# Mixers: filling products behind the first turned group, V ended and copied by chunks, the heads' averages in other banks

### Which function is being tuned?

```python
z = rmsnorm(h, attn_norm[l])
q, k, v, f_logit, xc, b_gate, c_gate = jnp.split(z @ w_in[l], split_at, axis=-1)
...
s = jnp.einsum('bhqd,bkhd->bhqk', qi, k, preferred_element_type=jnp.float32) * scale
s = s + ci[..., None] - cum[:, :, None, :]
s = jnp.where(pos[None, :] <= pi[:, None], s, -jnp.inf)
p = jax.nn.softmax(s, axis=-1)
return jnp.einsum('bhqk,bkhd->bqhd', p.astype(v.dtype), v)
...
conv = short_gated_conv(xc, b_gate, c_gate, conv_w[l])
mixed = jnp.concatenate([attn, conv.astype(attn.dtype)], axis=-1)
mixed = rmsnorm(mixed.reshape(bsz, L, N_MIX_GROUPS, HEAD_DIM), ...)
h = h + mixed @ w_out[l]
```

### Which lines change?

It has five parts. V's last six passes are made chunk by chunk (three chunks of 348 tokens, one bank each), and ScalarE copies each chunk as it ends; TensorE turns the tiles of the first two chunks before it waits for the third. At step 0, two of the eight filling passes are moved from ahead of the first scores to behind them. In later steps whose probabilities are turned in two or more groups, and where the filling product isn't a projection's first, no filling pass stands between scores and turning any more, and three stand behind the first group instead of two. VectorE's split of the fifth weight block stands behind the first maximum instead of ahead of it. The heads' averages go into the banks `po` and `pt`, now one tensor, and the next pair's K no longer waits for the logarithm.

```diff
+def project_by_chunk(nc, c, outs, wh, wl, cols, turn):
+    project(nc, c, outs, wh, wl, cols, b=turn)
+    return [project(nc, c, [out], wh, wl, [col], a=turn) for out, col in zip(outs, cols)]
...
-        pt = c.ps(ctx, "a_pt", [P, BANK])
-        po = c.ps(ctx, "a_po", [P, BANK])
+        po_pt = c.ps(ctx, "a_po_pt", [P, 2 * BANK])
+        po, pt = po_pt[:, 0:BANK], po_pt[:, BANK:2 * BANK]
...
-                    projected(2)
-
                     act.wait_ge(S["mixed"], i + 1)
-                    nc.scalar.activation(in_chunks(o[:]), by_chunk(pj[:]), ACT.Copy).then_inc(S["v_copied"], 1)
+                    for b in range(3):
+                        if b < 2:
+                            act.wait_ge(S["v_chunks"], i * 2 + (b + 1))
+                        else:
+                            projected(2)
+                        nc.scalar.activation(o[:, b * CH:(b + 1) * CH], pj[:, b * BANK:b * BANK + CH], ACT.Copy
+                                             ).then_inc(S["v_copied"], 1)
...
-                        nc.scalar.activation(tp[1][:, a:b], s3[:, a:b], ACT.Ln, bias=c.eps[:, 0:1]).then_inc(S["o_ln"], 1)
+                        nc.scalar.activation(tp[1][:, a:b], po_pt[:, a:b], ACT.Ln, bias=c.eps[:, 0:1]).then_inc(S["o_ln"], 1)
...
-                    split(4)
                     for s in range(STEPS + 2):
...
+                        if s == 0:
+                            split(4)
...
-                        cuts = [a, b, b, b] if s == 0 else [a, a + ahead, a + 3, b] if n >= 2 else [a, a + 2 * ahead, b, b]
+                        cuts = [a, b - 2, b, b] if s == 0 else [a, a, a + 3, b] if n >= 2 else [a, a + 2 * ahead, b, b]
...
-                    pe.wait_ge(S["o_ln"], i)
                     tile(i, 1)
                     pe.wait_ge(S["q_lo"], i + 1)
-                    tile(i, 2)
-
-                    for name in ("v_copied", "k_lo"):
-                        pe.wait_ge(S[name], i + 1)
+                    pe.wait_ge(S["split_lo"], i * WT + 5)
+                    for b, mm in enumerate(project_by_chunk(nc, c, OUTS[2], wh[0], wl[0], COLS[2], PASSES - 6)):
+                        mm.then_inc(S["v_chunks" if b < 2 else "projected"], 1)
+
+                    pe.wait_ge(S["k_lo"], i + 1)
+                    whole = (2 * CH - META) // P
+                    pe.wait_ge(S["v_copied"], i * 3 + 2)
                     for t in range(NT):
+                        if t == whole:
+                            pe.wait_ge(S["v_copied"], i * 3 + 3)
                         nc.tensor.transpose(s3[:, t * P:(t + 1) * P], o[:, META + t * P:META + (t + 1) * P], c.ident[:])
...
-                        average(tp[0], "averaged", a, b)
+                        average(po_pt, tp[0], "averaged", a, b)
```

More of the change, by code:

```diff
@@ L219, in mixers @@
                  "rden_done", "spread", "meta_kept", "o_scaled", "squared", "averaged", "rooted", "mixed", "cb_in", "taps_in",
-                 "x_copied", "u_done", "gated", "c_squared", "c_averaged", "c_rooted", "c_ln", "o_ln", "masks_made", "blanks_made", "own", "passed")
+                 "x_copied", "u_done", "gated", "c_squared", "c_averaged", "c_rooted", "c_ln", "o_ln", "masks_made", "blanks_made", "v_chunks", "own", "passed")
         S = {n: c.sem("a_" + n) for n in names}
@@ L739, in pair, with average @@
                 def pair(i, final):
-                    def average(sq, done, a=0, b=SEQ):
+                    def average(to, sq, done, a=0, b=SEQ):
                         for at in range(a, b, BANK):
-                            mm = nc.tensor.matmul(s3[:, at:at + BANK], c.blkavg[:], sq[:, at:at + BANK], start=True, stop=True)
+                            mm = nc.tensor.matmul(to[:, at:at + BANK], c.blkavg[:], sq[:, at:at + BANK], start=True, stop=True)
                         mm.then_inc(S[done], 1)
@@ L759, in fill @@
                             if a == 0:
-                                pe.wait_ge(S[("v_copied", "x_copied", "u_done", "gated")[t - 3]], i + 1)
+                                if t == 3:
+                                    pe.wait_ge(S["v_copied"], i * 3 + 3)
+                                else:
+                                    pe.wait_ge(S[("x_copied", "u_done", "gated")[t - 4]], i + 1)
                             tile(i, t, a, b)
-                    pe.wait_ge(S["o_ln"], i)
                     tile(i, 1)
                     pe.wait_ge(S["q_lo"], i + 1)
-                    tile(i, 2)
-                    for name in ("v_copied", "k_lo"):
-                        pe.wait_ge(S[name], i + 1)
+                    pe.wait_ge(S["split_lo"], i * WT + 5)
[4 more added lines that the diff above has]
+                    pe.wait_ge(S["v_copied"], i * 3 + 2)
                     for t in range(NT):
+                        if t == whole:
+                            pe.wait_ge(S["v_copied"], i * 3 + 3)
                         nc.tensor.transpose(s3[:, t * P:(t + 1) * P], o[:, META + t * P:META + (t + 1) * P], c.ident[:])
@@ L843, in pair @@
                             pe.wait_ge(S["c_squared"], i + 1)
-                            average(u, "c_averaged")
+                            average(s3, u, "c_averaged")
                     pe.wait_ge(S["c_ln"], i + 1)
```

### What did one profiled run look like?

One profiled execution on the slowest core, in us unless ns is written; L12 is line 12 of the kernel. 1 busy time (PEld: TensorE's weight loads), 2 busy tenths in 40 slices (PEclk: granted clock), 3 DMA queues, 4 the chain that ended last, 5 costly groups with the idle time before them and its releaser, 6 DMA issues. The chain is left out here.

```text
span 1297.5 us, 17871 instructions
## 1 busy us (share of the span) xinstructions
PE 1187.2 (91%) x6157; PEld 918.1 (71%) x6157; DVE 880.2 (68%) x1117; ACT 738.2 (57%) x882; POOL 81.9 (6%) x135
## 2 busy tenths in 40 slices
PE   5999999999999997699949999999999999999975
PEld 3888788779878885588736667666676666676642
DVE  7345635553563455666668898888988889888836
ACT  7344444443444434522247777777777777777723
POOL 0011011011010000011200000000000000000013
PEclk9999999999999998899969999999999999999988
DMA  6145353345331000574359999999999999999928
GB/s 182 51 114 122 83 129 81 89 118 125 89 90 48 17 18 1 200 312 160 151 209 349 385 397 395 389 390 392 391 403 400 389 389 392 399 399 392 387 78 337
DMA packets 86213, 306.28 MB, mean 236 GB/s; under 512 B 14664, under 2 KB 39240, under 8 KB 61600
## 3 DMA queue, kind: packets, MB, share of 16 engines
q1 hardware_dynamic: 67680, 241.83, 49.2%
q0 software_dynamic: 11328, 38.80, 10.9%
q10 hardware_dynamic: 7168, 25.17, 5.9%
HBM read 254.36 MB, written 51.41 MB: 236 GB/s over the span
## 5 line engine op out<-in xcount | busy, mean ns | idle before, releaser
L1483 DVE TENSOR_TENSOR m_wl<-raw,m_wh 128x2048 fp32r<-128x2048 f32 x192 | 437.1, 2288 | 75.7 <-ACT m_wh L1356 73.3
L1356 ACT ACTIVATE m_wh<-raw 128x2048 fp32r<-128x2048 f32 x192 | 367.8, 1918 | 131.4 <-PE m_py L131 50.7
L129 PE MATMUL m_pg<-m_wh,m_xh 128*96 128x512 f32 x256 | 104.7, 409 | 5.8 <-DVE m_xl L1487 4.6
L143 PE MATMUL a_pj<-zh,a_wh 128*128 128x348 f32 (+1 forms) x416 | 107.5, 355 | 1.0 <-DVE a_wl L495 1.0
L143 PE MATMUL a_pj<-zl,a_wh 128*128 128x348 f32 (+1 forms) x416 | 107.6, 355 | 0.0
L143 PE MATMUL a_pj<-zh,a_wl 128*128 128x348 f32 (+1 forms) x416 | 106.3, 352 | 0.0
L129 PE MATMUL m_py<-m_wh,m_hh 128*96 128x512 f32 x256 | 103.2, 403 | 2.3 <-DVE m_hl L1512 2.3
L129 PE MATMUL m_pu<-m_wh,m_xh 128*96 128x512 f32 x256 | 102.7, 401 | 0.0
L131 PE MATMUL m_pg<-m_wh,m_xl 128*96 128x512 f32 x256 | 102.2, 399 | 0.0
L130 PE MATMUL m_pg<-m_wl,m_xh 128*96 128x512 f32 x256 | 101.6, 397 | 0.0
L130 PE MATMUL m_py<-m_wl,m_hh 128*96 128x512 f32 x256 | 101.6, 397 | 0.0
(11 more groups left out here) (249 smaller groups left out, 2135.8 us busy)
## 6 DMA issues: line engine op xcount, KB each, us to landing
raw<-in_w_gate_dram SPq DMA_DIRECT2D x64, 1024.0 KB, 8.7
raw<-in_w_up_dram SPq DMA_DIRECT2D x64, 1024.0 KB, 8.2
raw<-in_w_down_dram SPq DMA_DIRECT2D x64, 1024.0 KB, 7.6
xrows<-a_kl POOLq DMA_DIRECT2D x51, 256.0 KB, 4.9
a_raw<-in_w_in_dram SPq DMA_DIRECT2D x24, 512.0 KB, 4.0
m_xg<-xrows ACTq DMA_DIRECT2D x32, 384.0 KB, 7.8
yrows<-m_ys ACTq DMA_DIRECT2D x32, 384.0 KB, 6.9
yrows<-a_kl POOLq DMA_DIRECT2D x33, 256.0 KB, 4.9
```

Source lines behind the costliest of these rows:

```text
L129: nc.tensor.matmul(out, xh, wh, start=first, stop=False)
L143: mm = nc.tensor.matmul(out, w[:, k, 0:m], z[:, k, at:at + n], start=n_pass == 0, stop=n_pass == PASSES - 1)
L1356: nc.scalar.activation(wh[s][:], raw[j][:], ACT.Copy).then_inc(S["w_hi"], 1)
L1483: nc.vector.tensor_tensor(wl[s][:], raw[j][:], wh[s][:].bitcast(F32), ALU.subtract).then_inc(S["w_lo"], 1)
```

### How fast was the old version?

| what | value |
|---|---|
| time, median of 3 (lowest to highest) | 1296.68 us (1295.74 to 1297.93) |
| time of the profiled execution | 1299.25 us |
| span of the profile | 1297.5 us |
| TensorE busy over the span | 1187.2 us (91%) |
| VectorE busy | 880.2 us (68%) |
| ScalarE busy | 738.2 us (57%) |
| TensorE busy from 80 to 500 us | about 55 to 56 of each 60 us |
| granted clock from 80 to 500 us | 1.00 |

### What was predicted before the run?

TensorE, busy over 90% of the mixers' time, was taken as the bound. Savings of 4.1 + 3.8 + 2.4 + 10 = 20 us, less 2 us for waits that move, gave 1278 us, range 1271 to 1288.

### Did it help?

Change in run time: -1.7%.

The changed kernel takes 1276.27 us (median; 1274.73 to 1277.55), the kernel before 1297.11 us in the same comparison (1295.74 to 1297.93): a ratio of 0.9834, 95% interval 0.982 to 0.9849, about 21 us less. The spans of the two profiles are 1297.5 and 1274.1 us. TensorE is busy for 1183.7 us of the latter, hardly less than before; its share rises from 91% to 93%. The work is the same, the idle time is shorter.

A forecast was written before the change was run, and what follows sets the result against it.

The forecast's parts named there:

- Bound by TensorE's idle time: Mixers' loop, four head pairs of about 120 us: TensorE bounds them, its work is unchanged, only idle time can be won.
- The 2 us taken off for waits that move elsewhere: Deduction from the 20 us sum of savings, for waits that would reappear at other places.
- V copied by chunks: V's copy: TensorE's 1.2 us wait per pair shrinks, as only the last third follows; about 1.0 us per pair, 4.1 us.
- The next pair's K without the wait for the logarithm: Next pair's K: the 1.27 us wait for the logarithm to leave the scores' banks, three times, goes; 3.8 us.
- The first scores: Step 0: two held-back passes cover the 0.8 us wait for the first maximum; net 2.4 us.
- 0.2 us that comes back: Step 0: with six passes, scores are reached at 199.2 but V's low part ends at 199.40, so 0.2 us is lost.
- The moved fillers: Waits for a turned group's low part: one more pass covers 0.48 us in eight steps; 2.6 us per pair, 10 in all.
- the two steps of 912 columns: Steps where VectorE is the limit, low part straight after the maximum: moving TensorE's pass changes nothing.
- about 0.35 us in the two of 656 columns: Moved fillers' saving in the two steps of 656 columns, where VectorE also limits: about 0.35 us.
- The way to a slower kernel: Without the pass between scores and turning, unfinished exponentials cost 0.8 us in 31 steps, 25 us; 1312 us; slower 0.04.
- What follows the mixers: The separate block after the mixers' loop: claimed to start earlier by as much as the mixers save.

### Why was the prediction right, and where a step missed?

The main cause: TensorE sets the length of the four pairs of heads, its work stayed the same, and four separate idle stretches were filled. The largest is the wait for the low part of a turned group of probabilities. With the filling passes moved behind the first turned group alone, that wait fell from 22.9 to 13.7 us and the time to 1289.68 us (ratio 0.993, interval 0.9906 to 0.9954); taking the same part out of the changed kernel brought the waits back and made a pair 2.32 us longer. Made alone, the moved fillers, the averages in other banks, V by chunks and the first scores shorten a pair by 2.33, 1.51, 1.15 and 0.60 us, together 5.59 us; the whole change shortens it by 5.59 us.

- Bound by TensorE's idle time, 1278 us in all (1271 to 1288): held, at 1276.27 us. The 2 us taken off for waits that move elsewhere were not needed, since in the pairs the savings add up without loss.
- V copied by chunks, forecast at 1.0 us per pair: measured 1.15 us a pair with that part alone. The wait of 1.21 us is gone, and the eight turnings take 1.26 us instead of 1.09.
- The next pair's K without the wait for the logarithm, forecast at 1.27 us in three places: the mechanism held, the term was too small. With that part alone a pair was 1.51 us shorter. The listed wait began at the modelled end of the averages; from start to start the gap shrank from 3.23 to 1.39 us, and 0.30 us of that went into a slower first pass of K.
- The first scores, forecast at 0.6 us per pair net of 0.2 us that comes back: measured 0.60 us alone, with the scores about 0.2 us late behind V's low part. What VectorE's moved split did in this by itself was not measured.
- The moved fillers, forecast at 2.6 us per pair: measured 2.33 us. That the two steps of 912 columns win next to nothing was right (0.46 us before, 0.41 us after in the first head; 0.50 and 0.46 us in the second), as the low part starts there straight after the maximum. The step that failed is a saving of "about 0.35 us in the two of 656 columns". The first head's step did that (0.53 to 0.19 us), the second head's did not (0.56 to 0.60 us). In the second head's, step 12, VectorE first finishes a tap of the convolution of 1.28 us, the maximum starts as soon as VectorE is through with that (0.19 us behind its own last copy, and not behind the scores), and the low part follows it. With the tap one step earlier the wait fell to 0.23 us and a pair by 0.41 us, about the 0.35 us that was missing.
- The way to a slower kernel, unfinished exponentials when turning starts one pass earlier: no such wait appears in the profile after, nor with the moved fillers alone.
- What follows the mixers "starts earlier by as much", unchanged in length: this missed. From the last averages to the end it took 774.0 us after and 777.1 us before, with the same program, and 772.7 us with V by chunks alone. Of the 23.4 us between the two profiles 20.3 lie ahead of the last averages and 3.1 behind; the medians lie 20.8 us apart. About 1.6 us of the 3.1 is TensorE's clock in the experts' last 24 products: about eight of them ran at the lower level before and none in the changed kernel. Why V's chunks go with this is open.

That the total came so near the sum of the terms, 20 us, is in part luck: by the parts made alone the fillers were worth about 0.8 us less than forecast over the four pairs, V and K together about 1.2 us more, and the stretch behind the mixers was in no term. The times of the four parts alone add up to 1.85% against the 1.66% of the whole change, further from each other than the periods but within their intervals.

### What carries over to other kernels?

Where one engine is busy nearly all the time, list its waits; each is a sum that a change can win, and in these pairs the four savings added up to within hundredths of a microsecond. The list's size can be off, as with the wait of 1.27 us that was worth 1.51. A filler between dependent pieces won most here behind the piece whose result has the longest way back (turning, high copy, low part), and nothing where the answering engine was still working off its own queue: read that engine's idle time ahead of its answer, in each step and not in one step of each size. A copy of a whole product was hidden by ending the product bank by bank, at the price of 0.34 us more on ScalarE, an engine with idle time.

### What did the runs show of the hardware?

TensorE's granted clock at the end of the same program differed between kernels whose only differences lay some 700 us and more ahead of it. In front of the experts' last 24 products TensorE waits 2.33 or 2.34 us for VectorE in every profile. In the kernel before, and in the three that have one part of the change but not V by chunks, about eight of the 24 products then run at the lower level (1.2 GHz): products of 512 columns take 0.63 us, start to start 0.43 us, and later, at 2.4 GHz, 0.39 us, start to start 0.23 us. In the four kernels with V by chunks all 24 have the full clock, and their first and last starts lie 5.4 instead of 7.0 us apart. The cause is not shown. The Trainium skill says in "TensorE: Matmul & The Clock Gate" (Part 1, What's actually happening) that the number of slow products at a kernel's start is "run-variable": the same kernel measures different numbers of them. These traces agree in so far as the same products show both cases, here at the end of a program and between kernels.

Eighteen products in a row by banks, six into each, start 0.16 us apart (187.53, 187.69, 187.85 in the changed kernel), as fast as the passes that change the bank at each product (0.48 us for three).
